# Routing of a mixture-of-experts layer: tile by tile inside the output projection, the overflow plan in portions between the expert blocks

### What is the reference?

```python
g_prob = jax.nn.softmax((xf @ rg_w + rg_b).astype(jnp.float32), axis=-1)
g_w, g_idx = lax.top_k(g_prob, 1)
e_logits = (xf @ re_w + re_b).astype(jnp.float32).reshape(t, N_EXPERT_GROUPS, EXPERTS_PER_GROUP)
e_logits = jnp.take_along_axis(e_logits, g_idx[:, :, None], axis=1)[:, 0]
e_prob = jax.nn.softmax(e_logits, axis=-1)
e_w, e_local = lax.top_k(e_prob, TOP_K)
e_w = e_w / jnp.sum(e_w, axis=-1, keepdims=True)
weights = (g_w * e_w).astype(h.dtype)
expert_idx = g_idx * EXPERTS_PER_GROUP + e_local
y = grouped_expert_ffn(xf, expert_idx, weights, w_gate, w_up, w_down)
...
    return (jax.nn.silu(xb @ w_gate[e]) * (xb @ w_up[e])) @ w_down[e]
```

### Which lines change?

- Join does the choice of experts of tiles 0 to 6 and the rows of tiles 0 to 4 as the tiles come by. TensorE transposes tile t-1 inside tile t's products, not behind them, and ranks and places earlier tiles there as well.
- Experts begins with the choice of tile 7 and the rows of tiles 5 to 7. That gives the rows of the first 32 blocks. Counts, the loop's plan and the weights of the results follow in portions behind VectorE's work of blocks 1, 3, 4, 5 and 7.
- The loads of the weights pause behind the first three pieces until the first gather has landed. The loop's count is read at blocks 11 or 12. The last low part before the loop moves from GpSimd to VectorE, and inside the loop the gate comes ahead of the split of the down weights.
- The experts stage ends without a barrier; its semaphores are cleared at the end of the next stage. In the first layer x isn't saved to DRAM (it is read again from the input), and the wait for the gain comes one result later.

```diff
+    layer, held, held_ctx = 0, [], None
+    def __init__(self, nc, pool_dmas=False, hold=False):
+        self.nc, self.ctx, self.sems, self.pool_dmas, self.hold = nc, ExitStack(), [], pool_dmas, hold
+        self.sem_ctx = ExitStack()
...
+        if self.hold:
+            Stage.held, Stage.held_ctx = self.sems, self.sem_ctx
+            self.ctx.close()
+            return
+        pool_dmas = self.pool_dmas or bool(Stage.held)
+        nums = sorted(s.num for s in self.sems + Stage.held)
...
+                    if results is None:
+                        return
...
-                dve.wait_ge(gain_in, 16)
                 for t in range(T):
                     if results and t + 1 < T:
                         results.add(dve, t + 1)
+                    if t == 0:
+                        dve.wait_ge(gain_in, 16)
...
+                    if t >= 2:
+                        pe.wait_ge(hot_ready, min(t - 1, IN_JOIN))
                     if t >= 1:
                         pe.wait_ge(lg_took, t)
                     for c in range(KD):
...
+                def rank(t):
+                    pe.wait_ge(selected, t + 1)
+                    pe.wait_ge(lg_took, t + 2)
+                    if t >= 1:
+                        pe.wait_ge(hot_ready, t)
+                    rank_tile(nc, k, r, t, 6).then_inc(ranked, 1)
+                def place(t):
+                    pe.wait_ge(hot_ready, t + 1)
+                    place_tile(nc, k, r, t).then_inc(placed, 1)
                 for t in range(T):
                     if t >= 2:
                         pe.wait_ge(x_ready, t - 1)
                     pe.wait_ge(y_lo_set, 2 * (t + 1))
                     for c in range(KD):
+                        if t >= 1 and c == KD // 2 + 1:
+                            turn(t - 1)
+                            if t >= 3:
+                                rank(t - 3)
+                            if t >= 4:
+                                place(t - 4)
                         if t == 0:
                             pe.wait_ge(w_lo_set, c + 1)
                         hi, lo = y_hi[:, t % 2, c, :], y_lo[:, t % 2, c, :]
...
                     if t >= 1:
-                        turn(t - 1)
-                    if t >= 2:
-                        router(t - 2)
+                        router(t - 1)
                 turn(T - 1)
-                router(T - 2)
+                place(IN_JOIN - 1)
                 router(T - 1)
...
-                    if t >= 2:
-                        take_logits(t - 2)
-                take_logits(T - 2)
+                    if t >= 1:
+                        take_logits(t - 1)
+                        dve.wait_ge(lg_took, t)
+                        if t >= 4:
+                            dve.wait_ge(placed, t - 3)
+                        select(nc, k, r, link, t - 1, selected)
+                    if t >= 2 and t - 2 < IN_JOIN:
+                        dve.wait_ge(ranked, t - 1)
+                        if t >= 4:
+                            dve.wait_ge(placed, t - 3)
+                        find_row(nc, k, r, link, t - 2, 6).then_inc(hot_ready, 1)
                 take_logits(T - 1)
...
+def select(nc, k, r, link, t, selected):
+    V = nc.vector
+    lgG = k.logits[:, t, 0:G]
+    lgE = k.logits[:, t, G:].rearrange("p (g e) -> p g e", g=G)
+    def pick(dst, val, best, rank, tmp):
+        link(V.tensor_reduce(best, val, AX, ALU.max))
+        link(V.scalar_tensor_tensor(tmp, val, best, rank, ALU.is_equal, ALU.mult))
+        link(V.tensor_reduce(r.top[:], tmp, AX, ALU.max))
+        link(V.tensor_scalar(dst, tmp, r.top[:, 0:1], None, ALU.is_equal))
+    gm, m1, m2 = (r.best[:, i:i + 1] for i in range(3))
+    if t == 0:
+        V.memset(r.before[:, 0], 0.0)
+    pick(r.goh[:], lgG, gm, k.c("rank4"), r.t4[:])
+    link(V.tensor_tensor(r.big[:], lgE, bc(r.goh[:].unsqueeze(2), P, G, EG), ALU.mult))
+    link(V.tensor_reduce(r.el[:], r.big[:].rearrange("p g e -> p e g"), AX, ALU.add))
+    pick(r.oh[:, 0, :], r.el[:], m1, k.c("rank8"), r.te[:])
+    link(V.scalar_tensor_tensor(r.el2[:], r.oh[:, 0, :], NEG, r.el[:], ALU.mult, ALU.add))
+    pick(r.oh[:, 1, :], r.el2[:], m2, k.c("rank8"), r.te[:])
+    for i in range(2):
+        ins = V.tensor_tensor(r.choice[:, t, i, :].rearrange("p (g e) -> p g e", g=G), bc(r.goh[:].unsqueeze(2), P, G, EG),
+                              bc(r.oh[:, i, :].unsqueeze(1), P, G, EG), ALU.mult)
+    link(ins)
+    link(V.tensor_tensor(r.both[:, t, :], r.choice[:, t, 0, :], r.choice[:, t, 1, :], ALU.add))
+    V.tensor_tensor(r.before[:, t + 1, :], r.before[:, t, :], r.both[:, t, :], ALU.add).then_inc(selected, 1)
+    for i in range(2):
+        V.tensor_scalar(r.token[:, t % 3, i, 0, :], r.choice[:, t, i, :], k.c("twice")[:, i:i + 1], None, ALU.mult)
+    V.tensor_scalar(r.token[:, t % 3, :, 1, :], r.choice[:, t], float(2 * P * t), None, ALU.mult)
+    V.tensor_scalar(r.gd[:, t, :], lgG, gm, None, ALU.subtract)
+    V.tensor_scalar(r.t8[:, t, :], r.el[:], m1, None, ALU.subtract)
+    return V.tensor_tensor(r.e2[:, t:t + 1], m2, m1, ALU.subtract)
+def rank_tile(nc, k, r, t, bank):
+    out = k.ps[:, bank, 64:64 + E]
+    ins = nc.tensor.matmul(out, k.lt_b[:], r.both[:, t, :], start=True, stop=(t == 0), skip_group_check=True)
+    if t:
+        ins = nc.tensor.matmul(out, k.ones_b[:], r.before[:, t, :], start=False, stop=True, skip_group_check=True)
+    return ins
+def find_row(nc, k, r, link, t, bank):
+    V = nc.vector
+    link(V.tensor_tensor(r.prod[:], r.choice[:, t], bc(k.ps[:, bank, 64:64 + E].unsqueeze(1), P, 2, E), ALU.mult))
+    link(V.tensor_reduce(r.rank[:, t, :], r.prod[:], AX, ALU.add))
+    return V.tensor_tensor(r.hot[:, t % 2], bc(k.c("iota").unsqueeze(1), P, 2, P), bc(r.rank[:, t, :].unsqueeze(2), P, 2, P),
+                           ALU.is_equal)
+def place_tile(nc, k, r, t):
+    for i in range(2):
+        ins = nc.tensor.matmul(k.ps[:, 7, 0:2 * E], r.hot[:, t % 2, i, :], r.token[:, t % 3, i].rearrange("p a e -> p (a e)"),
+                               start=(t == 0 and i == 0), stop=(t == T - 1 and i == 1), skip_group_check=True)
+    return ins
...
     def on_pe(pe):
+        for t in range(IN_JOIN, T):
+            if t == T - 1:
+                pe.wait_ge(selected, 1)
+            rank_tile(nc, k, r, t, t - IN_JOIN).then_inc(ranked, 1)
+        nc.tensor.matmul(k.ps[:, 3, 0:E], k.ones_b[:], r.before[:, T, :], start=True, stop=True).then_inc(totals_ready, 1)
+        for t in range(IN_JOIN, T):
+            pe.wait_ge(hot_ready, t - IN_JOIN + 1)
+            place_tile(nc, k, r, t).then_inc(placed, 1)
+    def rows_of(V, link, slots, src, n):
+        link(V.tensor_reduce(be[:, 0:n], src.rearrange("p (a b) -> p b a", a=2), AX, ALU.add))
+        link(V.tensor_scalar(none[:, 0:n], be[:, 0:n], 0.0, float(SKIP), ALU.is_equal, ALU.mult))
+        link(V.scalar_tensor_tensor(k.slots_i[:, slots], be[:, 0:n], -1.0, none[:, 0:n], ALU.add, ALU.add))
+        return V.tensor_scalar(k.rows_i[:, slots], k.slots_i[:, slots], 1, None, ALU.arith_shift_right)
     def on_dve(dve):
+        select(nc, k, r, link, T - 1, selected).then_inc(exp_in, 1)
+        for t in range(IN_JOIN, T):
+            dve.wait_ge(ranked, t - IN_JOIN + 1)
+            if t - IN_JOIN >= 2:
+                dve.wait_ge(placed, t - IN_JOIN - 1)
+            find_row(nc, k, r, link, t, t - IN_JOIN).then_inc(hot_ready, 1)
+        dve.wait_ge(placed, T - IN_JOIN)
+        rows_of(V, link, slice(0, E), k.ps[:, 7, 0:2 * E], E).then_inc(rows_ready, 1)
         dve.wait_ge(totals_ready, 1)
-        tot = k.ps[:, 1, 0:T * E].rearrange("p (t e) -> p t e", t=T)
-        link(V.tensor_reduce(cnt[:], tot.rearrange("p t e -> p e t"), AX, ALU.add))
+        link(V.tensor_copy(cnt[:], k.ps[:, 3, 0:E]))
+        return link
...
+    return on_act, on_pe, on_dve, {2: ended_on_pe, 6: more_on_pe}, {1: counts_on_dve, 3: plan_on_dve, 4: more_on_dve, 5: hot_on_dve,
+                                                                    7: rest_on_dve}
...
-    with Stage(nc, pool_dmas=True) as st:
+    with Stage(nc, hold=True) as st:
...
+                    if b == 12:
+                        n = turns(pool)
...
-                low_down(FIXED - 1)
                 scatter_of(FIXED - 2)
+                pool.wait_ge(more_ready, 1)
...
+                    if n == 3:
+                        sp.wait_ge(x_in[0], 16)
                     load(n % RAW, bass.ds(l * E + b, 1), part)
+                    if n == 4 * RAW:
+                        count = turns(sp)
...
+                    if b in plan_pe:
+                        plan_pe[b](pe)
                     pe.wait_ge(h_ready, b + 1)
                     turn_h()
-                pe.wait_ge(low_pool, FIXED)
+                    if b == 11:
+                        n = turns(pe)
...
-                act.wait_ge(routed, 1)
...
+                    act.wait_ge(used, j * 3 + (N + 2))
+                    silu(LS)
```

(97 more changed lines are left out.)

205 lines of the change are left out of this document (69 added, 136 removed).

### What did one profiled run look like?

One profiled execution on the slowest core, in us unless ns is written; L12 is line 12 of the kernel. 1 busy time (PEld: TensorE's weight loads), 2 busy tenths in 40 slices (PEclk: granted clock), 3 DMA queues, 4 the chain that ended last, 5 costly groups with the idle time before them and its releaser, 6 DMA issues. The chain is left out here.

```text
span 2118.9 us, 26981 instructions
## 1 busy us (share of the span) xinstructions
PE 1813.1 (86%) x10160; PEld 1457.6 (69%) x10168; DVE 1214.6 (57%) x1800; ACT 951.7 (45%) x1452; POOL 704.3 (33%) x384
## 2 busy tenths in 40 slices
PE   4999998788994999998279999887989849999970
PEld 4888976556883777777268899574668737777750
DVE  4431246766426788886464212775663278888855
ACT  4212345345212777775222122643552137777741
POOL 2000001300001899997110000031000029999953
PEclk9999999999995999999689999998899869999995
DMA  7111110040005899996541111000401179999936
GB/s 242 40 60 41 41 41 2 1 169 1 30 40 213 319 363 373 371 359 215 227 123 40 60 41 61 1 1 0 169 1 47 43 262 365 366 365 361 359 131 251
DMA packets 124223, 328.35 MB, mean 155 GB/s; under 512 B 31160, under 2 KB 54968, under 8 KB 121536
## 3 DMA queue, kind: packets, MB, share of 16 engines
q1 hardware_dynamic: 105376, 293.04, 37.9%
q0 software_dynamic: 18720, 33.60, 4.3%
HBM read 306.61 MB, written 54.56 MB: 170 GB/s over the span
## 5 line engine op out<-in xcount | busy, mean ns | idle before, releaser
L2108 DVE TENSOR_TENSOR w_low<-w_raw,w_high 128x2048 fp32r<-128x2048 f32 x130 | 376.3, 2927 | 117.7 <-ACT w_high L2034 117.6
L2034 ACT ACTIVATE w_high<-w_raw 128x2048 fp32r<-128x2048 f32 x192 | 362.8, 1914 | 52.8 <-DMA w_raw<-in_expert_w_up_dram 39.8
L1864 POOL TENSOR_TENSOR w_low<-w_raw,w_high 128x2048 fp32r<-128x2048 f32 x62 | 285.9, 4612 | 45.5 <-ACT w_high L2034 44.3
L1962 PE MATMUL banks<-w_high,xT_hi 128*128 128x512 f32 x512 | 215.4, 421 | 21.4 <-issue 14.9
L1232 POOL MEMSET Cg<- 128x512 f32 x2 | 1.0, 524 | 632.5 <-POOLq L163 632.5
L196 POOL TENSOR_SCALAR ssq<-ssq 128x1 f32<-128x1 f32 x56 | 17.8, 318 | 571.1 <-ACT over L1563 448.2
L1963 PE MATMUL banks<-w_high,xT_lo 128*128 128x512 f32 x512 | 205.0, 400 | 0.0
L1964 PE MATMUL banks<-w_low,xT_hi 128*128 128x512 f32 x512 | 204.4, 399 | 0.0
L475 PE MATMUL banks<-h_hi,w_hi 128*128 128x512 f32 x448 | 179.4, 400 | 10.6 <-DVE h_lo L598 8.0
L476 PE MATMUL banks<-h_lo,w_hi 128*128 128x512 f32 x448 | 177.4, 396 | 0.0
L477 PE MATMUL banks<-h_hi,w_lo 128*128 128x512 f32 x448 | 177.4, 396 | 0.0
(11 more groups left out here) (327 smaller groups left out, 4009.6 us busy)
## 6 DMA issues: line engine op xcount, KB each, us to landing
w_raw<-in_expert_w_gate_dram SPq DMA_DIRECT2D x128, 512.0 KB, 5.7
w_raw<-in_expert_w_up_dram SPq DMA_DIRECT2D x128, 512.0 KB, 14.0
w_raw<-in_expert_w_down_dram SPq DMA_DIRECT2D x64, 1024.0 KB, 16.1
w_ring<-in_w_in_dram SPq DMA_DIRECT2D x18, 1024.0 KB, 5.3
y_rows_in<-y_rows SPq DMA_DIRECT2D x16, 1024.0 KB, 9.2
x_saved<-x_res SPq DMA_DIRECT2D x16, 512.0 KB, 10.3
x_res<-x_saved SPq DMA_DIRECT2D x2, 4096.0 KB, 13.5
wo<-in_w_out_dram SPq DMA_DIRECT2D x2, 4096.0 KB, 23.3
```

The costliest lines, as they stand in the source:

```text
L1864: nc.gpsimd.tensor_tensor(low[:, n % RAW, :], raw[:, n % RAW, :], high[n % HIGH][:], ALU.subtract).then_inc(low_pool, 1)
L1962: nc.tensor.matmul(out, hi, w_hi[:, :, c, :], start=(part == 0 and c == 0), stop=False)
L2034: nc.scalar.activation(high[n % HIGH][:], raw[:, n % RAW, :], ACT.Copy).then_inc(high_set, 1)
L2108: nc.vector.tensor_tensor(low[:, n % RAW, :], raw[:, n % RAW, :], high[n % HIGH][:], ALU.subtract).then_inc(low_dve, 1)
```

### How fast was the old version?

| what | value |
|---|---|
| time, median of 3 runs | 2129.59 us (2128.7 to 2132.05) |
| the profiled execution's own time | 2120.84 us |
| its span | 2118.9 us |
| TensorE busy | 1813.1 us (86%) |
| VectorE busy | 1214.6 us (57%) |
| ScalarE busy | 951.7 us (45%) |
| GpSimd busy | 704.3 us (33%) |
| mean granted TensorE clock | 0.928 of full speed |

### What happened to the run time?

The kernel needs nearly the same time, 0.28% less.

The changed kernel takes 2122.17 us (median of 20 runs, 2117.81 to 2130.32) against 2128.77 us for the kernel before in the same call (20 runs): a ratio of 0.9972, 95% interval 0.9963 to 0.9982. It is faster by 6.6 us, not by 40.

A forecast was written before the change was run, and what follows sets the result against it. A chain of small VectorE operations between the last logits and the list of rows was taken to bound the kernel, TensorE nearly idle meanwhile. 2 x (17 - 5 + 7 + 1) = 40 us gave 2089 us, between 2068 and 2108 us.

The forecast's parts named there:

- The list of rows sooner by 15 us a layer: Between the last logits and the list of rows: chain of small VectorE operations cut to about 10 us instead of 25.
- The last logits sooner by 2 to 3 us: End of join: the last router product no longer waits for the one before it, taking 2 to 3 us more off.
- the forecast had 17: End of routing, each layer: the first expert product comes about 17 us earlier.
- The choice of a tile, 5 us on VectorE: In join: adds about 5 us of VectorE to each tile beside the products, which should fit.
- The way to a slower kernel that I named: In join: the choice of a tile holds TensorE up for seven tiles in two layers, 2160 us; slower had chance 0.04.
- Prefetch and planning cost 5 us a layer: Expert blocks: three pieces at the start in place of nine, some 13 us of VectorE planning; 5 us estimated for both.
- The loop's tail shorter by 7 us a layer: Loop's tail: 5.2 us before the first down projection go, and about 2 of 4.1 us before the transposes of h.
- The barrier, 1 us a layer: End of experts: the barrier and the wait for the gain give perhaps 1 us a layer.

### Why was the prediction wrong?

The prediction was 2089 us, between 2068 and 2108; measured were 2122.17 us against 2128.77. The direction was right; of 40 us, 6.6 came. The main cause: the plan's portions, put on VectorE between the expert blocks, cost 19 us in each layer, where the forecast had 5 us for them and for lost prefetch together. From the gate product of block 1 to that of block 10 the kernel before took 89.7 us and the changed one 108.9 and 108.4 us. With the counts and the plan left out, and constants in their place, it took 89.8 and 90.6 us again, and the kernel 2098.95 us.

**The list of rows sooner by 15 us a layer.** Right within a tenth: 25.0 and 26.1 us from the last logits to the list became 11.2 and 12.0. Behind the list 1.3 us went back: the first gathered block is transposed 6.8 us behind it (660.9 to 667.7 us) in place of 5.5 (670.6 to 676.1 us).

**The last logits sooner by 2 to 3 us, since their router product waits for nothing.** Wrong in sign: they come 1.5 and 1.8 us later, counted from join's first product. From the last product of W_out to the last logits it is 13.1 us in place of 16.1, as I had argued. But a transposition and router products that had stood behind the last tile's products now stand among them: first to last product takes 108.9 us in place of 104.3. I looked at the end of the chain and not at what was moved ahead of it on TensorE. So the first expert product comes 10.9 and 11.0 us sooner in a layer, where the forecast had 17. The choice of a tile, 5 us on VectorE, did fit beside the products: before and after, TensorE waits only once in join's products, 4.6 us at their start. The way to a slower kernel that I named, by TensorE waiting for that choice, did not happen.

**Prefetch and planning cost 5 us a layer.** This is the step that failed. For prefetch I took a price where none is seen in these blocks: with the weight loads not paused the nine blocks took 108.4 us in the second layer as in the changed kernel, and with the plan left out and the pause kept they took 90 us. For planning I compared VectorE's busy share (83%) with the plan's own 13 us; in front of the blocks the plan does take 14.2 us. Among them it costs more than that, for two reasons that the runs show.

- VectorE's operations on operands in SBUF, reductions apart, and GpSimd's subtraction exclude each other. Before the change VectorE's two subtractions (2.3 us each when alone) and GpSimd's (4.6 us) already filled 9.2 of a block's 9.9 us. VectorE's 83% and GpSimd's 95% each look like room, but what both need had 0.7 us left. In all five portions of both layers an operation met GpSimd's subtraction and finished only behind its end: four of the five 0.02 to 0.05 us behind it (a 128x32 operation took 3.15 us in place of 0.18 us), and the one of 128x2048, which needs 2.3 us of its own, 2.15 us behind it (5.27 us in all). With GpSimd's subtraction halved in the second layer, and every portion in place, the nine blocks took 90.2 us and VectorE was busy for 77.7 us in place of 93.3.
- VectorE takes its work in order, and the gate product stands behind the subtractions of the next weights. A portion that ends late pushes them into GpSimd's next subtraction: 8.8 us in place of 4.5 behind block 1, and TensorE waited 6.7 us for that one gate. Behind such waits its granted clock was at 0.50, and over the nine blocks at 0.92 in place of 1.00.

The Trainium skill states this lock in "SBUF — State Buffer", section "Who interferes with whom": a VectorE instruction with two SBUF inputs contends with a GpSimd instruction that reads SBUF, copies, casts and tensor_scalar can take the shared pair too, a tensor_reduce never does, and the one that comes second "fully blocks". The trace agrees: tensor_scalar took 3.15 us and cast 2.95 us in front of the end of a subtraction of GpSimd, while a tensor_reduce of 128x512 ran through in 0.68 us, in the middle of one.

**The loop's tail shorter by 7 us a layer.** Over-rated: 2.8 and 2.0 us from the gate of block 30 to the last down projection. The wait of 5.2 us in front of the loop's first down projection, behind GpSimd's subtraction, became one of 2.8 us: VectorE now forms that low part, ahead of block 30's low part of h. The last gate did come 6.4 and 5.9 us sooner behind that of block 30, and TensorE's wait of 4.1 us for it became 0.9 us. But behind the last gate 3.6 and 3.9 us were lost: the split of the last down weights now stands there (2.29 us on VectorE), and the twelve products of the last down projection, with TensorE idle for 3.2 us ahead of them, ran at a granted clock of 0.50 and took 5.5 us in place of 3.9 (first layer). With the old order of gate and split put back, the stretch from the gate of block 30 was 25.8 and 24.7 us against 25.0 and 25.0, but that kernel's median, 2131.43 us, lies 9 us above the changed kernel's; what the order is worth is open.

**The barrier, 1 us a layer.** Right: 0.8 and 1.0 us from the last products to the first addition of results.

**Not foreseen.** From block 10 to block 30 the changed kernel is 2.8 and 3.0 us faster. Before, some of these blocks took over 10 us while ScalarE waited for weights, 18.4 and 20.6 us in all between these gates; now it is 0.7 and 7.7 us. It doesn't come of the later start of the loads: without the pause these blocks took 197.7 and 198.6 us, against 199.7 and 200.5 in the kernel before. It goes with the nine blocks ahead of them. In the seven layers of all profiles in which those took about 90 us, the next twenty blocks took 198.8 to 202.1 us; in the nine layers in which they took 98.7 to 109.2 us, 196.8 to 198.6 us. So a part of what the nine blocks lose comes back behind them, as the loads get ahead meanwhile. That reason is argued from this comparison; no run tried it alone.

Added up, the profiled first layer gets -12.4 from routing and -6.7 from the blocks behind the tenth, the tail, the barrier and the start, and +20.7 from the nine blocks and join: it is 1.6 us longer than before, and the second layer 1.8 us. The medians differ by 6.6 us the other way, and the 10 us between the two accounts are open. The profiled executions aren't typical: that of the kernel before lies 7.9 us under its median, that of the changed kernel 4.8 us above. Two things vary between the profiled kernels: the clock in stages that the change does not touch (join began between 525.2 and 530.9 us), and the nine blocks, which in three first layers of edited kernels took 98.7 to 101.3 us, 6 us of this in one step where VectorE's subtraction started ahead of GpSimd's.

Moving the plan in front of the blocks avoids the loss: 2113.6 us against 2122.74 for the changed kernel and 2129.46 for the kernel before in the same call, with 9 us a layer paid in front of the blocks and 19 us a layer saved among them. That is 16 us of the forecast 40.

### What carries over to other kernels?

Room on an engine is not its idle share: before work goes to VectorE beside GpSimd, add up per iteration the operations of both that have their operands in SBUF (reductions on VectorE ran through here). Here the two engines were 83% and 95% busy, the sum of the exclusive operations was 9.2 of 9.9 us, and 14 us of small operations cost 19 us a layer. A small operation that takes 3 us where its neighbours take 0.2 us is the sign, and the engine whose instruction ends at the same moment is the cause. Work that can stand where the other engine is idle is cheaper there, even on the path, and an in-order queue makes a late portion cost again at the next operation that others wait for.

### What did the runs show of the hardware?

- The exclusion works both ways and by the order of starts. GpSimd's 128x2048 subtraction takes 4.6 us, and 5.88 us when VectorE's began first; VectorE's takes 2.29 us, and 6.58 us when GpSimd's began 0.4 us before it. In the nine layers with the plan among the blocks a difference of 6 us in one step went with that order.
- A memset on GpSimd counts as well for some operations. In the timeline after, GpSimd clears 128x3072 elements while VectorE chooses experts:

```profile
650.68 2.66 POOL L1972 MEMSET xg<- 128x3072 f32 x1 [9.84 <-POOLq L170]
...
651.17 0.16 DVE L1693 TENSOR_REDUCE route_top<-route_t 128x1 f32<-128x4 f32 x1
651.36 2.00 DVE L1694 TENSOR_SCALAR route_goh<-route_t,route_top 128x4 f32<-128x4 f32 x1
...
654.52 0.23 DVE L1694 TENSOR_SCALAR route_oh<-route_te,route_top 128x8 f32<-128x8 f32 x1
```

A tensor_scalar of four columns took 2.00 us and ended with the memset, its like took 0.23 us afterwards; the reduction ahead of it wasn't held. That is 1.8 us of the path of routing. In the kernel before, tensor_tensor operations with both operands in SBUF ran inside the same memset (646.55 to 649.21 us) at 0.19 us for 32 columns and 0.42 us for 256: this memset didn't hold them.

- With GpSimd's subtraction running, a tensor_reduce goes on and the tensor_tensor behind it waits for the end (737.37 us):

```profile
731.38 5.99 POOL L1965 TENSOR_TENSOR w_low<-w_raw,w_high 128x2048 fp32r<-128x2048 f32 x1 [2.08 <-ACT w_high L2147]
...
735.25 0.68 DVE L1844 TENSOR_REDUCE route_none<-route_sel 128x16 f32<-128x512 bf16 x1
735.96 1.43 DVE L1845 TENSOR_TENSOR route_pos<-route_pos,route_none 128x16 f32<-128x16 f32 x1
```
